# VectorE's order of work in the first layer of a two-block transformer kernel: a rotary product between two split halves, mixing weights split at earlier steps, the convolution scaled at later steps

### What is the reference?

```python
def hybrid_mixer(xn, cos, sin, w_in, g_q_a, w_q_b, g_kv_a, w_kv_b,
                 conv_w, conv_b, conv_ln_g, conv_ln_b, w_o):
    ...
    q_a, kv_a, k_rope, conv_in = jnp.split(xn @ w_in, [o1, o2, o3], axis=-1)
    q = (rms_norm(q_a, g_q_a) @ w_q_b).reshape(b, s, MLA_HEADS, QK_NOPE_DIM + QK_ROPE_DIM)
    kv = (rms_norm(kv_a, g_kv_a) @ w_kv_b).reshape(b, s, MLA_HEADS, QK_NOPE_DIM + V_HEAD_DIM)
    q_nope, q_rope = jnp.split(q, [QK_NOPE_DIM], axis=-1)
    k_nope, v = jnp.split(kv, [QK_NOPE_DIM], axis=-1)
    q_rope = apply_rope(q_rope, cos[:, :, None, :], sin[:, :, None, :])
    k_rope = apply_rope(k_rope, cos, sin)
    attn = causal_mla_attention(q_nope, q_rope, k_nope, k_rope, v)   # 8 heads
    a, gate = jnp.split(conv_in, 2, axis=-1)
    c = causal_depthwise_conv(a * jax.nn.sigmoid(gate), conv_w, conv_b)   # 31 taps, 512 channels
    c = jax.nn.silu(layer_norm(c, conv_ln_g, conv_ln_b))
    return jnp.concatenate([attn, c], axis=-1) @ w_o
```

### What was edited?

VectorE now makes the rotary product of q's third pair between the two halves of kv's split, where it made it after both; the rotary work on k goes ahead of the split of `pl`. The four splits of the first two mixing chunks move from loop steps 5, 6, 8, 9 (ScalarE) and 6, 7, 9, 10 (VectorE) to 4 to 7 and 5 to 8. The products of `cv` with the reciprocal deviation move from steps 13 and 14 to steps 14 and 16. No instruction is added or taken out.

```diff
--- before.py
+++ after.py
@@ -464,7 +464,7 @@
 
 
         PLE_HI_AT, PLE_LO_AT = (2, 3), (3, 4)
-        MIX_HI_AT, MIX_LO_AT = (5, 6, 8, 9), (6, 7, 9, 10)
+        MIX_HI_AT, MIX_LO_AT = (4, 5, 6, 7), (5, 6, 7, 8)
         TAPS_BEFORE, TAPS_BESIDE = 8, 3
         CSTAT_AT = 9
         O_TILES = ((0, 4, 1), (0, 2, 0), (2, 4, 0))
@@ -1421,10 +1421,10 @@
                 dve.wait_ge(w_hi_ready, 2 * c + 2)
                 V.tensor_tensor(lo[:, first:, 0:width], src[:, first:, :], f32(hi[:, first:, 0:width]), ALU.subtract).then_inc(w_lo_ready, 1)
 
-            def split_heads_at(c):
+            def split_heads_at(c, halves=(0, 1)):
 
                 slot = c % 2
-                for k in range(2):
+                for k in halves:
                     dve.wait_ge(w_hi_ready, 2 * c + k + 1)
                     to, src = by_kind(wlo, raw, slot, k)
                     V.tensor_tensor(to, src, f32(by_kind(whi, raw, slot, k)[0]), ALU.subtract).then_inc(w_lo_ready, 1)
@@ -1554,14 +1554,14 @@
 
             for j in range(1, 4):
                 query_rope(j)
-                if j == 1:
-                    split_heads_at(C0["kv"])
-            dve.wait_ge(p_hi, 1)
-            V.tensor_tensor(pl[:, :, :], ps[5][:, :].rearrange("p (k n) -> p k n", k=2), f32(ph[:, :, :]), ALU.subtract).then_inc(p_ready, 1)
+                if j < 3:
+                    split_heads_at(C0["kv"], (j - 1,))
             link(V.tensor_tensor(rope_t[R, 0, :], qkv[R, 5, :], trig, ALU.mult))
             V.tensor_copy(rope_t[NOPE:QHEAD, 1, :], rope_t[QHEAD:P, 0, :])
             link(V.tensor_copy(rope_t[QHEAD:P, 1, :], rope_t[NOPE:QHEAD, 0, :]))
             V.tensor_tensor(rope_t[R, 0, :], rope_t[R, 0, :], rope_t[R, 1, :], ALU.add).then_inc(krope_mul, 1)
+            dve.wait_ge(p_hi, 1)
+            V.tensor_tensor(pl[:, :, :], ps[5][:, :].rearrange("p (k n) -> p k n", k=2), f32(ph[:, :, :]), ALU.subtract).then_inc(p_ready, 1)
             dve.wait_ge(lam_exp, 1)
             link(V.tensor_tensor(lam_s[:, 5:6], lam_s[:, 2:3], lam_s[:, 3:4], ALU.subtract))
             V.tensor_scalar(lam_s[:, 4:5], lam_s[:, 5:6], LAM_INIT, None, ALU.add).then_inc(lam_one, 1)
@@ -1604,9 +1604,9 @@
                 if i == CSTAT_AT + 2:
                     dve.wait_ge(cnorm_ready, 1)
                     V.scalar_tensor_tensor(var[:, 0:N1], ps[6][:, N1:2 * N1], 1.0 / CONV_C, musq[:, 0:N1], ALU.mult, ALU.subtract).then_inc(cvar_ready, 1)
-                if i in (CSTAT_AT + 4, CSTAT_AT + 5):
+                if i in (CSTAT_AT + 5, CSTAT_AT + 7):
                     dve.wait_ge(cnorm_ready, 2)
-                    for m in ((0, 1), (2, 3))[i - CSTAT_AT - 4]:
+                    for m in ((0, 1), (2, 3))[(i - CSTAT_AT - 5) // 2]:
                         dve.wait_ge(c_mid, m + 1)
                         V.tensor_tensor(cv[:, m, :], cv[:, m, :], musq[:, 0:N1], ALU.mult).then_inc(cn_ready, 1)
                 if i == FIRST_E_AT[-1] + 1:
```

### What does the profiler show before the change?

One profiled execution on the slowest core, in us unless ns is written; L12 is line 12 of the kernel. 1 busy time (PEld: TensorE's weight loads), 2 busy tenths in 40 slices (PEclk: granted clock), 3 DMA queues, 4 the chain that ended last, 5 costly groups with the idle time before them and its releaser, 6 DMA issues.

```text
span 1091.9 us, 21695 instructions
## 1 busy us (share of the span) xinstructions
PE 1075.4 (98%) x8609; PEld 1029.8 (94%) x8609; DVE 778.4 (71%) x1398; ACT 614.8 (56%) x1179; POOL 342.5 (31%) x383
## 2 busy tenths in 40 slices
PE   9999999999999999999999999999999999999997
PEld 8976999999999999899999999999989999999886
DVE  5877589887668777868788544795566567887355
ACT  5657566556546667766565443674336555666432
POOL 3102423334412412246666111300033345665000
PEclk9999999999999999999999999999999999999999
DMA  8573448775665723225555555655414646565552
GB/s 235 132 202 117 118 123 220 209 203 164 195 202 162 224 78 117 78 80 191 175 174 168 179 188 176 230 173 186 155 39 147 200 161 231 190 194 173 192 194 96
DMA packets 196311, 182.10 MB, mean 167 GB/s; under 512 B 7120, under 2 KB 185715, under 8 KB 196083
## 3 DMA queue, kind: packets, MB, share of 16 engines
q1 hardware_dynamic: 195235, 175.74, 51.4%
q0 software_dynamic: 976, 4.99, 1.2%
HBM read 177.33 MB, written 1.05 MB: 163 GB/s over the span
## 4 chain that ended last, share of the span: by engine, by line
PE 93%; DVE 3%; ACT 2%; issue 1%; DVEq 0%; ACTq 0%; POOL 0%; POOLq 0%
PE ps L2060 25%; PE ps L2062 25%; PE ps L2061 25%; PE ps L2675 2%; PE ps L2673 2%; PE ps L2674 2%; PE ps L2507 1%; PE ps L2237 1%; PE ps L2640 1%; DVE wlo L1394 1%; PE ps L2618 1%; PE ps L2490 1%; PE ps L2272 1%; PE ps L2465 1%; PE ps L2588 0%
## 5 line engine op out<-in xcount | busy, mean ns | idle before, releaser
L1394 DVE TENSOR_TENSOR wlo<-raw,whi 128x1024 fp32r<-128x1024 f32 x316 | 394.3, 1284 | 159.0 <-ACT whi L850 157.7
L850 ACT ACTIVATE whi<-raw 128x1024 fp32r<-128x1024 f32 x315 | 317.5, 1051 | 185.4 <-PE ps L2062 126.2
L2060 PE MATMUL ps<-xh,whi 128*128 128x256 f32 (+1 forms) x880 | 247.8, 282 | 1.1 <-DVE xl L1441 0.7
L2062 PE MATMUL ps<-xh,wlo 128*128 128x256 f32 (+1 forms) x880 | 245.2, 279 | 0.0
L2061 PE MATMUL ps<-xl,whi 128*128 128x256 f32 (+1 forms) x880 | 245.2, 279 | 0.0
L2060 PE MATMUL ps<-xrh,whi 128*128 128x274 f32 (+2 forms) x832 | 240.7, 289 | 0.0
L2062 PE MATMUL ps<-xrh,wlo 128*128 128x274 f32 (+2 forms) x832 | 237.7, 286 | 0.0
L2061 PE MATMUL ps<-xrl,whi 128*128 128x274 f32 (+2 forms) x832 | 237.7, 286 | 0.0
L2060 PEld LDWEIGHTS ps<-xh,whi 128*128 128x128 f32 x880 | 165.4, 188 | 2.6 <-DVE xl L1441 0.9
L2061 PEld LDWEIGHTS ps<-xl,whi 128*128 128x128 f32 x880 | 165.4, 188 | 0.1
L2062 PEld LDWEIGHTS ps<-xh,wlo 128*128 128x128 f32 x880 | 165.4, 188 | 0.0
(11 more groups left out here) (388 smaller groups left out, 2079.2 us busy)
## 6 DMA issues: line engine op xcount, KB each, us to landing
raw<-ffn_w SPq DMA_DIRECT2D x128, 512.0 KB, 4.5
raw<-ret_w_in SPq DMA_DIRECT2D x48, 512.0 KB, 4.4
raw<-even_w_in SPq DMA_DIRECT2D x24, 512.0 KB, 4.8
raw<-w_ffn_gate SPq DMA_DIRECT2D x22, 512.0 KB, 4.0
raw<-w_ffn_up SPq DMA_DIRECT2D x22, 512.0 KB, 5.4
raw<-w_ffn_down SPq DMA_DIRECT2D x16, 512.0 KB, 4.5
raw<-ret_w_out SPq DMA_DIRECT2D x16, 512.0 KB, 4.3
raw<-w_in SPq DMA_DIRECT2D x11, 512.0 KB, 5.2
```

Of the source, the lines that this page charges most:

```text
L850: A(w_half(whi, 2 * use + slot, s), raw_half(raw, 2 * use + slot, s), ACT.Copy).then_inc(w_hi_ready, 1)
L1394: V.tensor_tensor(w_half(wlo, c, s), raw_half(raw, c, s), f32(w_half(whi, c, s)), ALU.subtract).then_inc(w_lo_ready, 1)
L2060: T.matmul(dst, w[0], x[0], start=first, stop=False)
L2062: return T.matmul(dst, w[1], x[0], start=False, stop=last)
```

### How fast was the old version?

| | us |
|---|---|
| median of 3 runs | 1094.11 (1093.72 to 1094.27) |
| the profiled execution | 1093.69 |
| its span in the trace | 1091.9 |
| PE busy | 1075.4 (98%) |
| DVE busy | 778.4 (71%) |
| ACT busy | 614.8 (56%) |
| POOL busy | 342.5 (31%) |

### What was expected?

TensorE is 98% busy, so only places where it waits can pay: 0.4 us ahead of the taps, 0.8 and 0.8 in the loop, 2.0 off 1094.11, giving 1092.1 us, range 1090.6 to 1093.8.

### What happened to the run time?

Change in run time: -0.15%.

The changed kernel takes 1092.36 us (median of 20 runs, 1091.86 to 1094.99), the kernel before 1093.96 in the same comparison: a ratio of 0.9985, 95% interval 0.9980 to 0.9991, so 1.6 us less, with an interval of about 1.0 to 2.2. The forecast was 1092.1 with a range of 1090.6 to 1093.8. The profiled execution after took 1092.07 us, its span 1090.3, 1.6 less than that of the kernel before.

The account below looks back on a forecast made before the run.

Parts of the forecast that it names:

- kv: Ahead of the taps: kv begins at once, its second half of weights comes later; some 0.7 of 0.88 us idle goes.
- The taps wait for diag_first: Behind kv the taps wait for diag_first, slowed by GpSimd's copy, which now starts 0.7 us sooner; gain 0.4 us.
- The splits of the mixing weights: In the loop after the taps, two ScalarE and two VectorE splits move to steps the taps hide: about 0.8 us.
- The later scaling: In the loop, VectorE's 0.48 us wait and 1.10 us scaled convolution no longer precede a maximum: 0.8 of 1.58 us.
- The way to a slower kernel: In the loop, second mixing chunk not landed at step 6; ScalarE and PE stall: 1095.2 us; slower by over 0.2%, 0.06.

### Why was the prediction right in sum and partly wrong in its terms?

The forecast was 1092.1 us, 2.0 under the kernel before; the change gave 1092.36, 1.6 less (interval 1.0 to 2.2). The main cause of the measured outcome is the loop of attention steps behind the convolution's taps, which got 0.97 us shorter in the trace; most of that comes from moving VectorE's scaling of the convolution behind the maximum of step 14. That part alone makes the loop 0.66 us shorter, and the whole kernel took 1092.96 us with it against 1093.84 without (ratio 0.9990, 0.9981 to 0.9999). Another 0.37 us come, ahead of the taps, from the reordered rotary work and kv split.

- **kv: the mechanism was right, the size a little high.** The prediction gave 0.7 us for starting kv between the halves of its split. Counted from the start of that split, kv ended 9.14 us later before and 8.57 after: 0.57.
- **The taps wait for diag_first: right.** diag_first is the first of VectorE's four products that spread the convolution's weights over a diagonal; the taps, TensorE's convolution matmuls, cannot start without it. It was said that the taps would not get the whole of kv's gain, as VectorE ends diag_first no sooner of itself, and that GpSimd's copy of k's rotary part is what makes diag_first take 2.82 us in place of 1.16. 0.4 was forecast; with the reordered rotary work and kv split alone the taps came 0.37 us sooner. The cause is shown: with the copy held back until diag_first was done, diag_first took 1.20 us and TensorE began the taps as soon as kv ended. In the changed kernel the stall did not go away: it moved to a subtraction of two single numbers, which took 1.39 us and ended when the copy did. The gain is that the split of pl, which reads one input from the accumulators' memory (PSUM), now runs beside the copy at its usual 0.69 us instead of ahead of it. The prediction counted 0.4 of the 0.7 us by which the copy starts sooner, without a working; counted from the start of kv's split the copy ended 0.61 us sooner, and diag_first 0.37, as it now starts only behind the copy and ends 1.31 us after it, where it ended 1.07 after it before.
- **The splits of the mixing weights: the term that was mis-sized.** The prediction counted 0.8 us for taking two ScalarE splits of 1.05 us and two VectorE splits of 1.22 out of the stretch behind the taps, although it named the sums for the statistics as work that fills TensorE there. Alone, the move made the loop 0.12 us shorter. The chain passed through the splits before; without them it passes through TensorE's sums (1.94 us), which stand in TensorE's order ahead of the next step's transposes, its exponential and the mean. With half of those sums left out, the changed kernel's loop became 0.86 us shorter, nearly all of the 0.87 taken from them. What little came sooner behind the sums, 0.31 us at the deviation, was partly lost again where the scaled convolution ran beside GpSimd's subtraction of the mean (1.29 us in place of 1.10). Nor did the taps hide all four splits, as the forecast had it: the last of VectorE's starts at 95.68 us, after the taps end at 94.96, but the chain does not pass through it.
- **The later scaling: right, and near in size.** 0.8 us was forecast; it gave 0.66 alone and 0.85 on top of the moved splits. Once it is in place the splits are worth 0.31 us in place of 0.12, all that they gain at the deviation: the two together gave 0.97, 0.19 above their sum. I put this down to the products, which now start after GpSimd's subtraction has ended and take 0.75 us; no run moved the subtraction by itself. The forecast treated the two as terms that add, which hid that the splits pay in full only with the later scaling.
- **The way to a slower kernel did not come about.** A mixing chunk that had not landed at step 6 would have held up ScalarE; the third split began at 91.79 us, directly behind ScalarE's square at 91.48.

That the forecast came within 0.3 us of the measured time is in part luck. Its two terms in the loop add to 1.6 us where the trace has 0.97, and the 2.0 was taken off 1094.11, while the kernel before measured 1093.96 beside the change. The traces account for 1.34 us of the 1.6; the rest lies within the interval and was not traced further; a rarer fall of TensorE's clock, told in the last section, may be part of it. The 0.97 is read from one trace each, but the length came out the same, to a hundredth, with and without the reordered rotary work.

### What carries over to other kernels?

When the chain of waits names an operation, ask what stands beside it that would end just as late: here the splits were on the chain, and taking them away showed sums on TensorE that ended nearly as late. Prices of two moves on one chain do not add: put the operation that waits longest behind the work that others need, and then see what the other move is still worth. And when GpSimd's work is moved, look at which VectorE operations it now runs beside: in these traces one that reads both inputs from the on-chip memory stood still, one that reads an input from PSUM did not.

### What did the runs show of the hardware?

A VectorE operation with both inputs in the on-chip memory and a GpSimd copy that reads it shut each other out, down to the smallest size: a subtraction of two single numbers took 1.39 us beside the copy and 0.14 without it, while the split of pl (one input in PSUM) kept its 0.69. The Trainium skill (SBUF — State Buffer, the section "Who interferes with whom") says that VectorE with two SBUF inputs contends with a GpSimd instruction that reads SBUF, and that whichever issues first blocks the other fully; the traces agree. In the changed kernel the copy began at 67.96 us, the subtraction at 68.46, and both ended at 69.85. New to me was who loses against a row of VectorE operations: with the copy held back, it began at 70.10 us beside three products that start at 69.87 and take 3.48, and took 5.00 us, about its own 1.89 behind their end.

TensorE's granted clock fell in the loop in one profiled execution. With the reordered rotary work alone, in that execution (1094.30 us, of runs from 1093.19 to 1094.62), it was 0.64 of full speed from 106 to 108 us and 0.50, the lower of its two levels (1.2 GHz), from 108 to 110, after TensorE had been idle for 0.82 us before 104.79; matmuls that take 0.28 us elsewhere took 0.41. TensorE's timeline and then the stretches (us, busy time of PE, PEld, DVE, ACT and POOL, clock, DMA share, GB/s) of that kernel:

```profile
104.79 0.41 PE L2310 MATMUL ps<-v,pt 128*128 128x64 f32 x2 [0.82 <-DVE fa L1597]
...
108.92 0.41 PE L2061 MATMUL ps<-pl,pw_hi 128*128 128x256 f32 x1
```

```profile
104.00:106.00 2.00, 0.99 (x7) 0.82 (x7) 2.00 (x12) 1.57 (x7) 0.00 (x0) 1.00 0.49 165
106.00:108.00 2.00, 2.00 (x12) 2.00 (x13) 1.05 (x5) 1.97 (x6) 0.00 (x0) 0.64 0.01 4
108.00:110.00 2.00, 2.00 (x12) 2.00 (x11) 1.18 (x4) 1.66 (x5) 0.57 (x1) 0.50 0.00 0
110.00:112.00 2.00, 2.00 (x19) 2.00 (x19) 0.39 (x2) 0.53 (x2) 0.87 (x2) 1.00 0.00 0
```

The kernel before had the same 0.82 us of idle time there and kept its clock in its profiled execution, and so did the kernel with the mixing splits alone, with 1.01 us; in the changed kernel the waits in that place are 0.16 and 0.21 us.

The mean granted clock of each run suggests that the later scaling also makes such a fall rarer. In the three kernels that scale the convolution at the old steps (the kernel before, and with the reordered rotary work or the moved mixing splits alone) it was 0.997 in 13 of 76 runs, among them the traced one; in the five with the later scaling it was 0.998 or 0.999 in all 62. In the kernel before, the 10 of 54 runs with 0.997 averaged 1094.79 us and the others 1093.77, which makes 0.2 us of its mean; this may be part of what the traces leave of the 1.6. Only one of the 13 has a trace, so that the others fell at the same place, and that the idle time there is the cause, is not shown.
